# Gate stage worked on in pairs of tiles, two norm steps and one product's last run placed elsewhere in the order

## The diff under test

Five edits:

1. Second norm, ScalarE: the root stands between the two chunks' high parts instead of behind both.
2. Second norm, VectorE: the inverse and the first pair's `relu` stand between the two chunks' low parts.
3. F2's first tile: the last run is cut 14 and 2 instead of 15 and 1.
4. The third norm's product stands ahead of G's tile 3 instead of tile 2.
5. G's VectorE operations go over two tiles at a time for tiles 0 to 5, in a new order; on ScalarE the first six sigmoids stand in a row, squares and gains of tiles 0 and 1 behind the sixth, those of tiles 2 to 5 behind the seventh, and then the eighth sigmoid.

```diff
-          "norm2": FIRST["F1"] + 3, "norm3": FIRST["G"] + 2}
+          "norm2": FIRST["F1"] + 3, "norm3": FIRST["G"] + 3}
...
-                    runs[-1:] = [runs[-1][:-1], runs[-1][-1:]]
+                    cut = -2 if stage == "F2" else -1
+                    runs[-1:] = [runs[-1][:cut], runs[-1][cut:]]
...
-            high_parts(HIGH_AFTER.get(FIRST["F1"] - 1, []))
+            high_parts(HIGH_AFTER[FIRST["F1"] - 1][:1])
             root("norm2")
+            high_parts(HIGH_AFTER[FIRST["F1"] - 1][1:])
...
+            for i in range(4):
+                sigmoid(i)
+            for i in range(4, KD):
+                sigmoid(i)
+                if i % 2:
+                    if i == KD - 1:
+                        act.activation(spare[:, 1:2], eps[:, 0:1], ACT.Sqrt)
+                    else:
+                        square_and_gain(0)
+                        square_and_gain(1)
+                elif i == KD - 2:
+                    for k in range(2, KD - 2):
+                        square_and_gain(k)
...
             parts = low_parts(FIRST["F1"])
-            for _ in parts:
-                pass
+            next(parts)
+            next(parts)
             inverse("norm2")
...
+                for _ in parts:
+                    pass
...
+            gate_pair(0)
+            gate_pair(1)
+            add_embedding(0, 2)
+            gate_pair(2)
+            add_embedding(2, 2)
+            gate_input(KD - 2)
+            add_embedding(4, 2)
+            gate_input(KD - 1)
+            add_embedding(KD - 2, 1)
...
-            add_embedding(KD - 1)
+            add_embedding(KD - 1, 1)
```

More of the change, by code:

```diff
@@ L906, in gain, with sigmoid, square_and_gain @@
                 act.activation(x3_gained[:, i, :], x3[:, i, :], ACT.Copy, scale=col(G_FIN, i)).then_inc(xf_done, 1)
-            for i in range(KD):
+            def sigmoid(i):
                 act.wait_ge(z_done, i + 1)
                 act.activation(z[:, i, :], z[:, i, :], ACT.Sigmoid, bias=col(B_PLE, i)).then_inc(g_done, 1)
[L911 to L918, removed]
+            def square_and_gain(i):
+                act.wait_ge(x3_done, i + 1)
+                act.activation(sq[:, i, 0:N], x3[:, i, :], ACT.Square).then_inc(sq4_done, 1)
+                gain(i)
+            for i in range(4):
[11 more added lines that the diff above has]
+                        square_and_gain(k)
             root("norm4")
@@ L1333, in _, with gate_pair @@
             inverse("norm3")
+            def gate_pair(p):
+                j, tiles = FIRST["G"] + 2 * p, slice(2 * p, 2 * p + 2)
+                done(j + 1)
+                banks = acc[:, bank_of(use_of(j)):bank_of(use_of(j)) + 2, 0:2 * N]
+                if p in G_SPLIT:
+                    rows = two_rows(halves, p)
+                    dve.tensor_reduce(rows, banks.rearrange("p b (s t) -> p b t s", s=2), AX_X, ALU.add).then_inc(g_summed, 1)
+                    dve.wait_ge(g_summed, p - G_SPLIT[0] + 1)
+                    dve.scalar_tensor_tensor(out=z[:, tiles, :], in0=rows, scalar=DOWN, in1=over_tiles(rstd[:, 0:N], 2),
+                                             op0=ALU.mult, op1=ALU.mult).then_inc(z_done, 2)
+                else:
+                    dve.tensor_tensor(z[:, tiles, :], banks[:, :, 0:N], over_tiles(rstd[:, 0:N], 2), ALU.mult).then_inc(z_done, 2)
             def gate_input(i):
@@ L1338, in gate_input, with add_embedding @@
                 done(j)
[L1339 to L1348, removed]
+                dve.tensor_tensor(z[:, i, :], bank(j), rstd[:, 0:N], ALU.mult).then_inc(z_done, 1)
+            def add_embedding(i, count):
+                tiles = slice(i, i + count)
+                dve.wait_ge(g_done, i + count)
                 dve.wait_ge(pe_done, i // 2 + 1)
-                dve.tensor_tensor(t_pe[:, i, :], z[:, i, :], pe_out[:, i, :], ALU.mult).then_inc(t_done, 1)
-                dve.wait_ge(t_done, i + 1)
-                dve.tensor_tensor(x3[:, i, :], x2[:, i, :], t_pe[:, i, :], ALU.add).then_inc(x3_done, 1)
+                dve.tensor_tensor(t_pe[:, tiles, :], z[:, tiles, :], pe_out[:, tiles, :], ALU.mult).then_inc(t_done, count)
+                dve.wait_ge(t_done, i + count)
+                dve.tensor_tensor(x3[:, tiles, :], x2[:, tiles, :], t_pe[:, tiles, :], ALU.add).then_inc(x3_done, count)
             dve.wait_ge(v_stored, 16)
[L1355 to L1358, removed]
+            gate_pair(0)
[7 more added lines that the diff above has]
+            add_embedding(KD - 2, 1)
             def late_square(i):
```

## The computation

```python
h = rmsnorm(x, g_mix); z = h @ w_in + b_in          # GLU | gMLP u, v | branch gates
...                                                  # branches A and B, merged into m
x = x + m @ w_o                                      # stage O, gives x1
hf = rmsnorm(x, g_ffn)                               # second norm
x = x + square(relu(hf @ w_ff1)) @ w_ff2             # stages F1 and F2, give x2
gate = sigmoid(rmsnorm(x, g_ple) @ w_ple_gate + b)   # third norm, stage G
x = x + gate * (p_l @ w_ple)                         # gives x3
y = rmsnorm(x, g_final)                              # fourth norm
```

## The kernel as it stood

| | us |
|---|---|
| median of 3 runs (lowest, highest) | 289.41 (289.27, 289.62) |
| the profiled execution's own time | 292.31 |
| its span on the slowest core (core 0) | 290.5 |
| its span on the fastest core (core 7) | 287.5 |
| core 0: TensorE busy | 279.6 (96%) |
| core 0: VectorE busy | 254.6 (88%) |
| core 0: ScalarE busy | 207.5 (71%) |
| core 0: GpSimd busy | 98.1 (34%) |
| a weight chunk's transfer, issue to landing, median of 77 | 18.7 |

### Its profile

How to read it: one execution, slowest core, us unless ns; L and a number is a source line. 1 busy time by engine, 2 the same in 40 slices (tenths; PEclk the granted TensorE clock), 3 DMA queues, 4 the chain that set the end, 5 groups by cost and what they waited for, 6 DMA issues and landing times.

```text
span 290.5 us, 6733 instructions; the slowest of 8 cores (287.5 to 290.5 us)
## 1 busy us (share of the span) xinstructions
PE 279.6 (96%) x2646; PEld 272.9 (94%) x2646; DVE 254.6 (88%) x507; ACT 207.5 (71%) x415; POOL 98.1 (34%) x116
## 2 busy tenths in 40 slices
PE   8999999998999999999999999999999999999892
PEld 8999999998998999999999999999998999999791
DVE  2458999999999799999589889999999998885894
ACT  4456789996979844995167893949598668775583
POOL 1082456975590052001154641424433011122000
PEclk9999999999999999999999999999999999999999
DMA  6999999999999999999999999999999999997001
GB/s 152 318 325 324 334 318 336 312 254 336 305 321 345 334 341 332 339 317 339 318 347 320 332 330 330 336 342 311 335 335 333 338 339 332 345 319 283 17 0 74
DMA packets 13711, 87.16 MB, mean 300 GB/s; under 512 B 1648, under 2 KB 2416, under 8 KB 3824
## 3 DMA queue, kind: packets, MB, share of 16 engines
q1 hardware_dynamic: 12528, 84.84, 88.7%
q10 hardware_dynamic: 1152, 1.89, 2.3%
HBM read 85.13 MB, written 1.60 MB: 299 GB/s over the span
## 4 chain that ended last, share of the span: by engine, by line
DVE 37%; DMA 25%; PE 21%; ACT 7%; issue 6%; SPq 2%; POOL 1%; DVEq 0%; POOLq 0%; ACTq 0%
DMA weights_ring<-weights_in 25%; DVE w_lo L1096 14%; DVE acc L1088 11%; PE acc L529 9%; PE acc L554 6%; PE acc L562 3%; ACT w_hi L730 3%; DVE halves L1301 3%; DVE relu L1306 2%; ACT vn L821 2%; DVE a_rows L1106 1%; DVE vsq L1026 1%; PE aux L609 1%; DVE f L1175 1%; DVE rstd L1044 1%
## 5 line engine op out<-in xcount | busy, mean ns | idle before, releaser
L1096 DVE SCALAR_TENSOR_TENSOR w_lo<-weights_ring,w_hi 128x1024 f16<-128x1024 f32 x94 | 116.0, 1269 | 10.0 <-ACT w_hi L730 9.9
L730 ACT ACTIVATE w_hi<-weights_ring 128x1024 fp32r<-128x1024 f32 x94 | 93.9, 1047 | 18.9 <-DMA weights_ring<-weights_in 18.8
L529 PE MATMUL acc<-h,weights_ring 128*128 128x132 f32 (+1 forms) x576 | 67.6, 277 | 0.9 <-DMA weights_ring<-weights_in 0.9
L529 PEld LDWEIGHTS acc<-h,weights_ring 128*128 128x128 f32 x576 | 66.4, 189 | 1.1 <-issue 1.1
L1088 DVE SCALAR_TENSOR_TENSOR acc<-glu,pt,acc 128x128 f32<-128x128 f32 x145 | 38.5, 353 | 0.0
L554 PE MATMUL acc<-f_hl,w_hi 128*128 128x264 f32 x256 | 35.4, 290 | 0.5 <-DVE f L1175 0.5
L554 PE MATMUL acc<-xg_hl,w_hi 128*128 128x264 f32 x224 | 33.9, 293 | 0.3 <-DVE relu L1306 0.3
L554 PEld LDWEIGHTS acc<-f_hl,w_hi 128*128 128x128 f32 x256 | 32.2, 189 | 0.7 <-POOL f_hl L988 0.7
L988 POOL TENSOR_TENSOR f_hl<-f,f_hl 128x264 fp32r<-128x264 f32 x16 | 17.5, 1095 | 36.0 <-ACT f L891 36.0
L554 PEld LDWEIGHTS acc<-xg_hl,w_hi 128*128 128x128 f32 x224 | 28.8, 189 | 0.5 <-DVE relu L1306 0.5
L760 ACT ACTIVATE prod<-glu,pt 128x128 f32<-128x128 f32 x90 | 28.9, 399 | 0.0
(11 more groups left out here) (159 smaller groups left out, 456.0 us busy)
## 6 DMA issues: line engine op xcount, KB each, us to landing
weights_ring<-weights_in SPq DMA_DIRECT2D x77, 1024.0 KB, 18.7
weights_ring<-first_tiles_in SPq DMA_DIRECT2D x4, 512.0 KB, 9.4
v_out<-v_kept SPq DMA_DIRECT2D x1, 792.0 KB, 22.0
x<-x_in SPq DMA_DIRECT2D x2, 324.0 KB, 4.3
wm<-ws_t_in ACTq DMA_DIRECT2D x1, 512.0 KB, 9.6
bs_p<-bs_p_in ACTq DMA_DIRECT2D x1, 512.0 KB, 19.7
y_out<-m SPq DMA_DIRECT2D x1, 264.0 KB, 2.1
y_out<-m ACTq DMA_DIRECT2D x1, 264.0 KB, 2.4
```

What stands on the lines that cost most here:

```text
L529: last = pe.matmul(bank(j, n), w, operand(k), start=k == 0, stop=k == depth - 1)
L730: act.activation(high, raw, ACT.Copy, scale=UP).then_inc(w_hi_done, 1)
L1096: dve.scalar_tensor_tensor(out=lower, in0=raw, scalar=UP, in1=high.bitcast(F32), op0=ALU.mult, op1=ALU.subtract).then_inc(w_lo_done, 1)
```

## On the chip

The kernel needs nearly the same time, 0.21% more.

| | us |
|---|---|
| before, median of 14 runs beside it | 289.54 |
| after, median of 14 runs | 290.36 |
| ratio, 95% interval | 1.0021 [1.0011, 1.0031] |
| after, the profiled execution (longest span) | 289.54 (287.8) |

The change makes the kernel slower by 0.6 us (0.3 to 0.9). The two medians alone differ by 0.8. On the 289.41 of the prediction the ratio gives 290.0: inside the range of 288.7 to 290.2, just above the 289.5 to 289.9 given for my own case, and on the very edge between "within 0.2%" and "slower"; the forecast was 289.7. One of the 14 runs of after (331.47 us) and most runs on two chips of the experiments had cores at a lower granted clock (0.81 to 0.95): the ratio leaves them out, and on those two chips only cores at 0.985 or more are compared, by their spans.

What follows compares the result with a forecast made beforehand. The prediction took TensorE to pace the slowest core through F2 and followed the start of G's eighth sigmoid: 0.67 us gained upstream, spent by ScalarE's list, net +0.32 on 289.41, so 289.7 us, range 288.7 to 290.2.

Steps and rivals of the forecast that it cites:

- my own case: Whole kernel: TensorE's gain is spent by ScalarE's list in G; 289.7 us, range 289.5 to 289.9, chance 0.47.
- Core 7 is the picture: Choice of core: core 7, paced by TensorE in F2, shows what sets the time, span 287.5 us.
- the picture of core 0: Rival choice of core: paced by its weight stream, ScalarE idle 3.68 us until a chunk of weights landed.
- Second norm: Edits 1 and 2: TensorE's wait before F1's tile 6 goes whole, -0.30 us; later VectorE work keeps its time.
- F2's first tile: Edit 3: no wait before block 30; tile 1 begins 0.67 us earlier, of which 0.30 is the second norm's.
- Third norm: Edit 4: frees nothing on core 7; VectorE's work is delayed by a harmless 0.5 us, inverse near 271.1.
- VectorE in G: Edit 5: two-tile operations take 0.43 us; VectorE is free at 274.5, before TensorE ends tile 5 at 275.15.
- ScalarE's list: Stage G: 3.90 us without a wait from fifth to eighth sigmoid, which starts at 280.25 against 279.93 before.
- The sum: Whole kernel: TensorE's 0.67 us gain is spent and 0.3 more, +0.32 us on 289.41, giving 289.7 us.
- The gain kept: Rival in G: the eighth sigmoid follows its input, -0.67 to -0.76 us, 288.7 us; chance 0.13.
- The weight stream: Rival: weights pace the slowest core, F1 and F2 gains are hidden; -0.1 to -0.3 us, 289.2; chance 0.18.
- The slower one: Rival: F1's last pair comes 0.5 us later or more, G's list costs its full 1.0 us, 290.4; chance 0.15.

Runs made afterwards that it cites:

- the list with the free sigmoid (the second of the three): Changed kernel, ScalarE's squares and gains 0 and 1 behind fourth sigmoid, squares 2 to 5 behind seventh, gains 4 to 7 behind root: span 287.1 us, before 287.3.
- the chip with many of them: The changed kernel run once more against before, on a chip where several cores waited for the last weights: ratio 0.9969 [0.9940, 0.9998].

## Afterwards

### Why the prediction was nearly right, point by point

- *Core 7 is the picture.* Right for the run that gave the result: all eight spans from 286.5 to 287.8. Other chips gave the picture of core 0.
- *Second norm.* The wait before F1's tile 6 went, right. "VectorE's total work up to the next reduction is the same, so all that follows on VectorE keeps its time" is **the step that failed**: the same operations took 0.57 us more beside GpSimd, and the last pair came 0.5 later in the median.
- *F2's first tile.* Expected -0.67 against core 7. Core 7 and four others of the profile showed 49.79 to 49.84, which is -0.70; cores 4 to 6 showed 50.14 to 50.16, -0.37, with a wait of 0.32 to 0.34 us before block 30, and they have the three longest spans. Over all profiles it was -0.37 in the median. The agreement of core 7 was luck in part: there most of the added 0.57 was made good by a later meeting of a low half with GpSimd, which fell shorter (1.43 us for the half instead of 1.78). "It can't be much more anywhere" was true, but not for its reason, that the last pair keeps its time; I should have asked how much less.
- *Third norm.* Inverse expected 6.15 us behind G's start, measured 6.06. Right that the 0.5 us do no harm; that "the edit frees nothing" missed 0.15, and 1.1 on cores whose weights came late.
- *VectorE in G.* Each two-tile operation took the 0.43 chosen; VectorE waited 0.51 for TensorE before tiles 4 and 5, as said. Two tiles in one operation did take less of VectorE (0.43 us) than two operations (0.30 each), and it brought nothing: VectorE only waits longer.
- *ScalarE's list.* Expected 3.90 without a gap, measured 3.89. Eighth sigmoid 15.30 behind G's start by the working, 15.27 measured.
- *The sum.* +0.99 in G up to the sigmoid was measured as 0.96, and 0.07 of it came back behind it: +0.89 at the last multiplication. -0.67 upstream was -0.37. So +0.5 instead of +0.32. Both lie inside the +0.6 (0.3 to 0.9) measured, so it is the places and not the time that show the missed 0.3.
- *Rivals.* The gain kept: fell, and the list with the free sigmoid (the second of the three) shows that this rival was only open with another order. The weight stream: its -0.1 to -0.3 was -0.05 on such cores by the places; the -0.9 in time on the chip with many of them is more than that, and unexplained. The slower one: its condition, a last pair 0.5 us late, came true by another mechanism than the two I named, but the condition was drawn too early. By the prediction's own figures a pair 0.5 late is ready at 223.56, TensorE is there at 223.21, and 0.32 of the 0.67 is left; all of it is gone only at 0.82. So its 290.4 was not reached.

### What to carry to other kernels

When operations are moved on a full VectorE, list what GpSimd does at the new moment: the sum of the durations is kept only if the same neighbours meet. An engine's list that is written in batches hands its whole batch to the last item, so find what ends last before anything is batched; here the last result's sigmoid had no slack and got eight operations in front of it. And ask for each edit on which kind of core it pays: in the changed kernel edit 4 was worth 0.15 us on one kind and 1.1 on the other.

### What the runs showed of the hardware

A low half of weights (128x1024, two inputs in SBUF) took 1.21 us alone and 1.78 beside a GpSimd operation of 0.83; a 128x132 multiplication took 0.30 alone and 0.53 beside a GpSimd square of 0.41. Because of such meetings the F1 part falls into levels 0.35 us apart on cores of one run (49.8 and 50.15, or 50.15 and 50.5), although all run the same program at the same clock. In the profile of after on the chip of the result no core's stage G was late for its last weights. On another chip the third norm's inverse was late on five of eight cores and the eighth sigmoid on three, with spans up to 291.2 us; there the times, with intervals some 2 us wide, could not show a gain of 0.5 us upstream.
